# Delta-net tail and merge of a hybrid encoder layer: row transposes ahead of the last gate products, first weight split moved into the tail, row splits ahead of the second

**Profile.** How to read it: one execution, slowest core, us unless ns; L and a number is a source line. 1 busy time by engine, 2 the same in 40 slices (tenths; PEclk the granted TensorE clock), 3 DMA queues, 4 the chain that set the end, 5 groups by cost and what they waited for, 6 DMA issues and landing times. The chain is left out here.

```text
span 1641.5 us, 25827 instructions
## 1 busy us (share of the span) xinstructions
PE 1540.8 (94%) x9786; PEld 1289.7 (79%) x9786; DVE 987.3 (60%) x1456; ACT 701.3 (43%) x1235; POOL 337.1 (21%) x249
## 2 busy tenths in 40 slices
PE   8999999999999999999899999989989699999990
PEld 8999888888778778777688887878768578888870
DVE  5433376676566666653444444543355689999995
ACT  3222243333444544443332333233450277777762
POOL 0333143450434433333000000100001000001005
PEclk8999999999999999999999999999999699999995
DMA  8222231221211111212333433244201899999944
GB/s 268 75 67 74 78 78 51 77 77 27 78 52 41 52 42 50 53 40 64 117 94 98 141 102 109 109 164 118 77 3 51 320 365 398 398 400 400 398 186 167
DMA packets 219731, 228.08 MB, mean 139 GB/s; under 512 B 9601, under 2 KB 165377, under 8 KB 219521
## 3 DMA queue, kind: packets, MB, share of 16 engines
q1 hardware_dynamic: 216336, 214.89, 40.0%
q0 software_dynamic: 3312, 12.06, 2.0%
HBM read 210.68 MB, written 16.25 MB: 138 GB/s over the span
## 5 line engine op out<-in xcount | busy, mean ns | idle before, releaser
L260 PE MATMUL bank<-xres_lo,ring_lo 128*128 128x512 f32 x1088 | 408.3, 412 | 2.7 <-PEq L175 1.8
L260 PEld LDWEIGHTS bank<-xres_lo,ring_lo 128*128 128x128 f32 x1088 | 204.7, 188 | 46.9 <-issue 2.2
L260 PE MATMUL bank<-xT_lo,ring_lo 128*128 128x512 f32 x448 | 175.6, 392 | 0.0
L260 PE MATMUL bank<-m_yhi,ring_lo 128*128 128x512 f32 x384 | 123.1, 394 | 6.1 <-DVE yT_lo L1655 6.1
L241 ACT ACTIVATE ring_lo<-ring 128x1024 fp32r<-128x1024 f32 x80 | 84.4, 1057 | 87.0 <-PE bank L260 85.2
L246 POOL TENSOR_TENSOR ring_lo<-ring,rs_hi 128x1024 fp32r<-128x1024 f32 x32 | 78.8, 2481 | 202.3 <-ACT rs_hi L241 202.3
L246 POOL TENSOR_TENSOR ring_lo<-ring,ring_lo 128x1024 fp32r<-128x1024 f32 x36 | 85.8, 2382 | 137.7 <-ACT ring_lo L241 137.7
L275 PE MATMUL bank<-rs_hi,xres_lo 128*128 128x256 f32 x384 | 110.8, 289 | 2.7 <-issue 2.7
L275 PE MATMUL bank<-ring_lo,xres_lo 128*128 128x256 f32 x384 | 108.2, 282 | 0.0
L275 PE MATMUL bank<-rs_hi,xT_lo 128*128 128x256 f32 x384 | 108.1, 282 | 0.0
L246 DVE TENSOR_TENSOR ring_lo<-ring,ring_lo 128x1024 fp32r<-128x1024 f32 x44 | 53.8, 1226 | 69.6 <-ACT ring_lo L241 69.0
(11 more groups left out here) (473 smaller groups left out, 3740.5 us busy)
## 6 DMA issues: line engine op xcount, KB each, us to landing
ring<-in_mix_w_in SPq DMA_DIRECT2D x104, 512.0 KB, 3.9
yT<-in_moe_w_gate SPq DMA_DIRECT2D x8, 2048.0 KB, 14.8
yT<-in_moe_w_up SPq DMA_DIRECT2D x8, 2048.0 KB, 15.0
w<-in_moe_w_gate SPq DMA_DIRECT2D x8, 2048.0 KB, 15.6
yT<-in_moe_w_down SPq DMA_DIRECT2D x8, 2048.0 KB, 13.7
w<-in_moe_w_up SPq DMA_DIRECT2D x8, 2048.0 KB, 15.2
w<-in_moe_w_down SPq DMA_DIRECT2D x8, 2048.0 KB, 13.3
expert_rows<-e_ye SPq DMA_DIRECT2D x16, 512.0 KB, 10.7
```

The source lines that it names most:

```text
L260: ins = nc.tensor.matmul(bank[:, 0:cols], a, b[:, k, :], start=(k + m == 0), stop=(k == KT - 1 and m == 2))
```

**Starting point.**

| | before |
|---|---|
| time, median of 3 runs (lowest to highest) | 1643.9 us (1642.12 to 1644.32) |
| profiled execution's own time | 1643.47 us |
| its span in the profile | 1641.5 us |
| mean granted TensorE clock | 0.968 |
| busy: PE / DVE / ACT / POOL | 94% / 60% / 43% / 21% of the span |
| last head's row scales (ACT L1277) end | 786.95 us |
| last row transposes (PE L1019) | 790.29 to 790.89 us |
| last tanh of the gate products (ACT L1187) | 790.49 to 791.09 us |
| first product of the merge (PE L260) | 796.95 to 804.25 us |

**Computes.**

```python
def hybrid_mixer(x, w_in, ...):
    (gdn_qkv, gdn_z, gdn_a, gdn_b, ssd_xbc, ..., gate_logits) = split_columns(x @ w_in)
    y_gdn = gated_deltanet_branch(...)      # 8 heads of 128
    y_ssd = ssd_branch(...)
    y_ret = retention_branch(...)
    gates = jax.nn.sigmoid(gate_logits).reshape(bsz, seq, N_BRANCH, D_MODEL)
    merged = (gates[:, :, 0] * (y_gdn @ w_proj_gdn)
              + gates[:, :, 1] * (y_ssd @ w_proj_ssd)
              + gates[:, :, 2] * (y_ret @ w_proj_ret))
    return merged @ w_out
```

**Modification.** In the last head the row transposes come after 6 blocks of gate products instead of 10, and the last 4 blocks follow them. ScalarE's and VectorE's halves of the first projection weight split (slot 0) are done in the last head, ScalarE's after the row scales and VectorE's after the gated product. In the merge the row splits (8 tiles) come first and the split of slot 1 behind them.

```diff
--- before.py
+++ after.py
@@ -1144,9 +1144,11 @@
                         fill(4)
                         if prep:
                             first_t(h + 1)
-                        fill(6)
+                        fill(6 if prep else 2)
                         pe.wait_ge(q_["on_ready"], h + 1)
                         turned(C, lambda n: o[:, n, :]).then_inc(q_["oT_psum"], 1)
+                        if not prep:
+                            fill(4)
 
                     for j in range(2, 4):
                         g.features3(pe, j, 0, hi, xhi, xlo, bank=bank_of(j, 0))
@@ -1278,6 +1280,8 @@
                         ins.then_inc(q_["on_ready"], 1)
                         if prep:
                             copy_t(h + 1)
+                        else:
+                            prj_g.split_hi(act, 0, 0, gdn_hi)
                         if gemm:
                             tanh(2, h + 2)
                         else:
@@ -1507,6 +1511,8 @@
                         dve.wait_ge(q_["oT_psum"], h + 1)
                         nc.vector.scalar_tensor_tensor(out=yT[:, 0, ds(h, 1), :].rearrange("p a c -> p (a c)"), in0=C[:, :], scalar=nw_g[:, 0:1], in1=sz[:, p, :],
                                                        op0=ALU.mult, op1=ALU.mult).then_inc(q_["y_done"], 1)
+                        if not prep:
+                            prj_g.split_lo(dve, nc.vector, 0, 0, gdn_hi)
 
                     dve.sem_inc(q_["y_done"], 1)
                     for j in range(3):
@@ -1618,10 +1624,9 @@
 
                         nc.scalar.activation(tile_of(yhi[:, 1 - at % 2], k), tile_of(yT[:, parts[at][1]], k), ACT.Copy).then_inc(q_["y_hi"], 1)
 
-                    parts[0][0].split_hi(act, 0, 0, hi)
-                    parts[0][0].split_hi(act, 1, 0, hi)
                     for k in range(KT):
                         y_hi(0, k)
+                    parts[0][0].split_hi(act, 1, 0, hi)
                     for at, (g, b, turns) in enumerate(parts):
                         def body(i, more):
                             for j in range(4):
@@ -1654,10 +1659,9 @@
                         y, y_l = [tile_of(x_[:, parts[at][1]], k) for x_ in (yT, ylo)]
                         nc.vector.tensor_tensor(y_l, y, tile_of(yhi[:, 1 - at % 2], k).bitcast(f32), ALU.subtract).then_inc(q_["y_lo"], 1)
 
-                    parts[0][0].split_lo(dve, nc.vector, 0, 0, hi)
-                    parts[0][0].split_lo(dve, nc.vector, 1, 0, hi)
                     for k in range(KT):
                         y_lo(0, k)
+                    parts[0][0].split_lo(dve, nc.vector, 1, 0, hi)
                     for at, (g, b, turns) in enumerate(parts):
                         def body(i, more):
                             for j in range(4):
```

**After the run.** The edit hardly moved the run time (-0.23%).

| | before | after the change |
|---|---|---|
| time, median (lowest to highest), 20 runs each | 1644.78 us (1641.44 to 1648.04) | 1641.57 us (1636.74 to 1646.14) |
| ratio after/before, 95% interval | | 0.9977 (0.9970 to 0.9985) |
| profiled execution: time, span | 1643.47, 1641.5 us | 1640.37, 1638.4 us |
| mean granted TensorE clock | 0.968 | 0.970 |
| TensorE idle between the two stages | 6.06 us | 3.19 us |

By the ratio, which is not that of the two medians, the change makes the kernel faster by 0.23%, 3.8 us (2.5 to 4.9); the two medians lie 3.2 us apart.

What follows compares the result with a forecast made beforehand. TensorE was taken to set the pace, its 6.06 us gap before the merge reaching the kernel's end. A 3.0 us shorter gap plus 0.5 us of clock sum to 3.5 us: 1640.4 us, range 1638.4 to 1642.3.

Steps and rivals of the forecast that it cites:

- A gap shorter by 3.0 us: Between delta net and merge: TensorE starts at 794.0 us instead of 796.95, its gap shrinking from 6.06 to 3.1 us.
- 0.62 to the start of its residue: Behind the barrier in the merge: 0.53 us for ScalarE's first row rounding and 0.09 of signal before VectorE's residue.
- No new wait in the tail: Last head: row scales are ready at 786.95 us, before the transposes' new place at about 787.4.
- The second weight split was to come in time: Merge: it ends at about 799.3 us, before the first product needs it at 801.2.
- 7.2 us for that product: Start of the merge: the first product of 24 matmuls was taken to be 7.2 us long.
- a fixed 1.5 us of matmul time: Start of the merge: the clock, still 0.50 at 799 us, costs about 1.5 us of matmul time.
- give back 0.5 us on average: Clock behind the shorter gap: the drop was given 7 in 10, so 0.5 us returns on average.
- its unlikely bad case: Merge: clock still drops, stays low 3 to 4 us longer under matmuls, costing 2 us; 1644.5 us; slower overall 0.04.

Runs made afterwards that it cites:

- kept busy: Extra matmuls with unused results on TensorE behind the barrier: six added to the change, 1638.18 us, ratio 0.9954; eighteen added to the kernel before, 1644.34 us, 0.9993.

**Why the prediction was right, and the one step that missed.**

**The main cause.** The kernel became faster because TensorE waits less between the delta net and the merge: 3.19 us instead of 6.06. Before, ScalarE and VectorE split two weight tiles behind the barrier (2.00 and 2.36 us) before the first row residue that TensorE needs; now one split runs in the last head beside the gate products, and the other behind the row splits. With the clock held at 1.00 by extra matmuls in both kernels, gap and first product together take 11.83 us without the change and 9.00 with it: 2.83 us, the difference of the gaps. A gap shorter by 3.0 us was forecast; the 0.1 us too much lies between the barrier and the first matmul, where the first row tile needed 1.50 us and not 1.40: 0.66 instead of 0.62 to the start of its residue, 0.68 for the residue as forecast, and 0.16 to the matmul, for which the forecast had left 0.1.

**Both halves are needed.** The gaps show it. With the second weight split put back ahead of the row splits the gap is 4.75 us and the ratio to the kernel before 0.9991 (0.998 to 1.0001). With the transposes put back behind the gate products it is 4.49 us and 0.9985 (0.9973 to 0.9996); both intervals overlap that of the whole change (0.9970 to 0.9985), so the times alone would not tell. In the second case VectorE does its half of the moved split after TensorE has finished (1.9 us after its last matmul), and every engine waits for it at the barrier.

**No new wait in the tail.** It was forecast that the transposes find their input ready: the row scales end at 787.09 us and the transposes start at 787.67, with no idle time before them. The second weight split was to come in time: it ends at 799.44 us and the product that needs it can start at 802.88 at the earliest. That margin of 3.4 us is made by the slow first product: with the clock held at 1.00 by extra matmuls it is 0.6 us. The forecast took 7.2 us for that product, where the profile before shows 7.30; nothing depends on the difference.

**The gain is not taken back behind the stage.** From the first product's end to the end of the span it is 835.2 to 837.9 us in eight traces (the change twice and kept busy twice, the kernel before as it is and kept busy, and the two with a part undone), with no tie to the gap. This spread of 2.7 us is as large as the gain, so single runs do not show it; the 20 runs of each kernel do.

**The step that missed: the clock.** The forecast priced a fall of the clock at a fixed 1.5 us of matmul time, as in the kernel before, and let the clock give back 0.5 us on average, because a shorter gap should drop it less often. It fell in both traces of the change, and its price was not fixed. In the first trace the clock stood at 0.50 for 6.8 us, just as long as before, but the shorter gap took up only 0.6 us of that where the longer one had taken 3.6: TensorE worked 6.2 us at 0.50 instead of 3.2, and the product took 8.64 us, against 7.30 before. So 1.3 us of the gain was lost there, and that trace won its total of 3.1 us only because the stages behind took 1.7 us less. In the second trace the low stretch was 3.4 us long, 3.1 of it with TensorE at work, and the product took 7.24 us, about as long as before. The traces with a part of the change undone fit in between: 6.8 us at 0.50 in both, 4.8 and 4.6 us of it with TensorE at work, products of 8.04 and 7.92 us. The forecast had named a longer low stretch under work, but only as its unlikely bad case. It added that case up from the 1640.4 us that already hold the 0.5 us of clock; without them its terms give 1644.9 us and not 1644.5.

Held at full clock, the product takes 5.8 us; the change leaves 1.4 to 2.8 us there. With six extra matmuls behind the barrier, their results unused, the kernel took 1638.18 and 1638.46 us in two trials (ratios 0.9954 and 0.9956), where the change alone took 1641.57 and 1640.94 (0.9977 and 0.9970). In the first trial of each the intervals lie just apart (0.9941 to 0.9968 and 0.9970 to 0.9985); in the second, where the two ran side by side, they overlap (0.9944 to 0.9969 and 0.9960 to 0.9979). A gain in time is likely by these numbers, but not settled. The Trainium skill, "TensorE: Matmul & The Clock Gate", Part 1, says that where the clock changes relative to the work varies from run to run of the same kernel; the trace agrees, with 8.64 and 7.24 us for the same matmuls behind the same 3.19 us.

**The size.** Predicted 1640.4 us, 3.5 us less; measured 3.8 us less by the ratio (2.5 to 4.9), and 4.9 (3.5 to 6.6) in the second trial. The gap explains 2.8 to 2.9 us, which is inside the first interval and below the second; whether the clock on average gives something back at this place, which two traces of the change and one of the kernel before can't say, stays open. The forecast's total lay close, then, with one term that is shown (the gap) and one that is not (0.5 us of clock); that the sum fits this well is in part luck.

**Why the runs scatter.** The change's 20 runs spread over 9.4 us, and their granted clock goes with them (correlation of span and clock -0.92). Four of the 20:

| span, us | mean granted clock |
|---|---|
| 1634.8 | 0.972 |
| 1638.4 | 0.970 |
| 1641.1 | 0.968 |
| 1644.2 | 0.967 |

0.005 of clock share over 1640 us is 8.2 us of work at full speed, nearly the whole spread; this is an estimate, which takes TensorE to be at work in the low stretches. The two traces of the change show a part of where it comes from: at the stage boundaries near 1020 and 1212 us the clock stood at 0.50 for 3.4 us each in the first trace and for 6.8 us each in the second, and behind the first product the second took 1.6 us longer (837.1 against 835.5).

**What to carry to other kernels.**

At a stage boundary, list what each engine does between the barrier and the first operand that TensorE needs, and move out of it whatever has its inputs earlier (here a weight tile that had already landed) or is needed later (the second weight tile); then look at which engine comes last to the barrier, or the moved work only makes it open later. Work that the moved piece depends on, here four transposes, can be pulled forward, here at no cost because their own input was ready. Do not price a fall of the clock by what it cost behind the longer gap: part of the low stretch lay in that gap, and when the gap shrinks it comes to lie on work. Cheap matmuls with unused results in the remaining gap are worth a trial of their own where the clock is seen to fall in it; in the kernel before they shortened the first product by 1.5 us, but its time by nothing clear of the noise.

**What the runs showed of the hardware.**

An idle stretch of 3.19 us was enough for the clock to fall to 0.50 in both traces of the change. With matmuls behind the first 1.71 or 1.88 us of the gap it stayed at 1.00 in all three traces. Gaps as short are not safe everywhere: in the kernel before it fell at 1080.1 us, behind gaps of 1.78 and 1.73 us with 1.3 us of transposes between them.

The fall need not come in the gap. After the change TensorE stood still for 2.98 us at a later boundary, the clock was still 1.00 when it resumed at 1021.66, and it fell at 1022.3, into its work:

```profile
1021.66 0.47 PE L1737 MATMUL bank<-yT_lo 128*128 128x512 f32 x1 [2.98 <-PEq L175]
```

```profile
1021.00:1022.00 1.00, 0.34 (x2) 0.33 (x3) 0.00 (x0) 0.51 (x1) 0.00 (x0) 1.00 1.18 346
1022.00:1023.00 1.00, 1.00 (x5) 0.76 (x4) 0.85 (x2) 1.00 (x3) 0.00 (x0) 0.65 1.18 297
```

The low stretch at the start of the merge was 6.8 us long in four of the five traces that have one, with gaps of 3.19, 4.49, 4.75 and 6.06 us, and 3.4 us in the fifth, with a gap of 3.19. How much of it lies on gapless work differs for one and the same kernel: in the first trace of the change 0.50 held until 800.4 us, through 6.2 us of gapless matmuls, in the second until 797.8 us, through 3.1 us of them.

At 0.50 three matmuls of 128x512 take 1.28 us (795.23 to 796.51 in the first trace), 427 ns each; at 1.00 0.69 us (801.08 to 801.77), 230 ns each. The Trainium skill, "TensorE: Matmul & The Clock Gate", Part 1, gives 426.7 and 215.7 ns from start to start for back-to-back matmuls of this length: the low clock agrees, and at full clock these matmuls, each with its own weight load, measure 230.
